# A streaming encoder trunk on eight cores: the gate block ahead of the out projection, v ahead of the conv statistics, and the first tile's conv behind all input blocks

### What is the reference?

```python
def layer(x, conv_hist, w_in, a_ln_g, a_ln_b, a_ws, a_bias, b_conv_w, b_conv_b,
          b_ln_g, b_ln_b, w_out, post_ln_g, post_ln_b):
    h = jnp.einsum('bsd,de->bse', x, w_in)               # 1024 -> 6 blocks of 512
    u, v, ga, bv, bg, gb = jnp.split(h, ...)
    u = jax.nn.gelu(u, approximate=False)
    v = layer_norm(jax.nn.gelu(v, approximate=False), a_ln_g, a_ln_b)
    y_a = u * spatial_gating(v, a_ws, a_bias) * jax.nn.silu(ga)   # 128-position chunks, 8 heads
    a = bv * jax.nn.sigmoid(bg)
    c, new_hist = depthwise_causal_conv(conv_hist, a, b_conv_w, b_conv_b)   # width 31
    y_b = jax.nn.silu(layer_norm(c, b_ln_g, b_ln_b)) * jax.nn.silu(gb)
    y = jnp.einsum('bse,ed->bsd', jnp.concatenate([y_a, y_b], axis=-1), w_out)
    x_new = layer_norm(ALPHA * x + y, post_ln_g, post_ln_b)
    return x_new, new_hist, v
```

### What was edited?

The gb block moves from behind the conv to in front of the out projection of the tile before. In all tiles but the first, v moves in front of the statistics of the conv output, and VectorE does the statistics of v ahead of the reciprocal root of the conv's variance, and the shift for v behind it. In the first tile the order is bg, bv, gb, v, u, bt, ga, conv, statistics, sgu, and the loads of the second tile's xT and of o0 and o1 are issued once the first shuffle has landed; xT of the first tile is loaded ahead of bg. Two scratch operands of the bias are kept in other buffers. Functions of ScalarE and VectorE are split so that their parts follow the order of TensorE.

```diff
--- before.py
+++ after.py
@@ -129,23 +129,29 @@
             pb.add((n, "bg", m), "A")
         for m in range(4):
             pb.add((n, "bv", m), "D")
+        for m in range(4):
+            pb.add((n, "gb", m), "A")
         if n:
             ring_out(units[n - 1])
-        for m in range(4):
-            pb.add((n, "conv", m), "A")
-        for m in range(4):
-            pb.add((n, "gb", m), "A")
-        pb.add((n, "mean", 0), "A")
-        pb.add((n, "sq", 0), "D")
+            for m in range(4):
+                pb.add((n, "conv", m), "A")
         for j in range(un.nj):
             pb.add((n, "v", j), "A")
+        if n:
+            pb.add((n, "mean", 0), "A")
+            pb.add((n, "sq", 0), "D")
         for m in range(4):
             pb.add((n, "u", m), "A")
+        if n == 0:
+            for l in range(DEPTH):
+                pb.add(("bt", l), "D")
         for m in range(4):
             pb.add((n, "ga", m), "A")
         if n == 0:
-            for l in range(DEPTH):
-                pb.add(("bt", l), "D")
+            for m in range(4):
+                pb.add((n, "conv", m), "A")
+            pb.add((n, "mean", 0), "A")
+            pb.add((n, "sq", 0), "D")
         for m in range(4):
             pb.add((n, "sgu", m), "D")
     ring_out(units[-1])
@@ -245,8 +251,8 @@
         agc, cbc, bgc, bbc = (lambda l, m: cvec[:, l, 0, m:m + 1]), (lambda l, m: cvec[:, l, 1, m:m + 1]), \
             (lambda l, m: cvec[:, l, 2, m:m + 1]), (lambda l, m: cvec[:, l, 3, m:m + 1])
         tril_f = mean_sb[:, 0:128]
-        avb_f = [sgb[:, l, :] for l in range(DEPTH)]
-        vbb = [vn[:, l, :] for l in range(DEPTH)]
+        avb_f = [cT[:, l, :] for l in range(DEPTH)]
+        vbb = [csq[:, l, :] for l in range(DEPTH)]
         junk = nt_a[:].bitcast(BF16).rearrange("p (b t) -> p b t", t=TT)
         half = lambda t, h: t[:, 2 * h:2 * h + 2, :].rearrange("p m t -> p (m t)").bitcast(F32)
         tmpd = [half(cbf, 0), half(cbf, 1), half(csq, 0), half(csq, 1)]
@@ -381,16 +387,21 @@
                 e.wait_ge(*xT_ready(n))
                 pe_in_block(e, un, "bg")
                 pe_in_block(e, un, "bv")
+                pe_in_block(e, un, "gb")
                 if n:
                     pe_out(e, units[n - 1])
-                pe_conv(e, un)
-                pe_in_block(e, un, "gb")
-                pe_stats(e, un)
-                pe_v(e, un)
-                pe_in_block(e, un, "u")
-                pe_in_block(e, un, "ga")
-                if n == 0:
+                    pe_conv(e, un)
+                    pe_v(e, un)
+                    pe_stats(e, un)
+                    pe_in_block(e, un, "u")
+                    pe_in_block(e, un, "ga")
+                else:
+                    pe_v(e, un)
+                    pe_in_block(e, un, "u")
                     pe_bias(e)
+                    pe_in_block(e, un, "ga")
+                    pe_conv(e, un)
+                    pe_stats(e, un)
                 pe_sgu(e, un)
             pe_out(e, units[-1])
...
-        def act_unit(e, un):
...
+        def act_gb(e, un):
+            n, T = un.n, un.T
             if n:
-                act_out(e, units[n - 1])
                 e.wait_ge(s_yb, 4 * n)
+            for m in range(4):
+                key = (n, "gb", m)
+                e.wait_ge(s_grp, pb.full(key))
+                e.activation(out=sgb[:, m, 0:T], in_=bank(key)[:, 0:T], func=AF.Silu).then_inc(s_ev["A"], 1)
...
+        def act_conv(e, un):
+            n, l, T = un.n, un.layer, un.T
+            if n:
                 e.wait_ge(s_ya, 4 * n)
             else:
                 e.wait_ge(s_vec, 16)
-                e.wait_ge(s_vbb, DEPTH)
+                e.wait_ge(s_grp, pb.full(("bt", DEPTH - 1)))
...
+
+        def act_mean(e, un):
...
+        def act_v(e, un):
+            n, PT = un.n, un.pt
             e.wait_ge(s_ev["D"], pb.empty((n, "bv", 3)))
-            for j in range(nj):
...
+        def act_vn(e, un):
+            n, l, PT = un.n, un.layer, un.pt
             e.wait_ge(s_vsh, n + 1)
-            if n == 0:
-                e.wait_ge(s_grp, pb.full(("bt", DEPTH - 1)))
-            for j in range(nj):
+            for j in range(un.nj):
...
+
+        def act_unit(e, un):
+            n = un.n
+            act_bg(e, un)
+            act_gb(e, un)
+            if n:
+                act_out(e, units[n - 1])
+                act_conv(e, un)
+                act_v(e, un)
+                act_mean(e, un)
+                act_u(e, un)
+                act_vn(e, un)
+                act_ga(e, un)
+            else:
+                act_v(e, un)
+                act_u(e, un)
+                act_vn(e, un)
+                act_ga(e, un)
+                act_conv(e, un)
+                act_mean(e, un)
             act_cs(e, un)
...
-        def dve_vstats(e, un):
...
+
+        def dve_vshift(e, un):
+            n, nj, PT = un.n, un.nj, un.pt
...
@@ -639,15 +692,18 @@
                     e.wait_ge(s_grp, pb.full((n - 1, "conv", 3)))
                     dve_wst(e, 1)
                 dve_bv(e, un)
-                if n == 0:
-                    dve_bias_operands(e)
                 if n:
                     dve_out(e, units[n - 1])
-                dve_rstd(e, un)
-                dve_vstats(e, un)
+                    dve_vbn(e, un)
+                    dve_rstd(e, un)
+                    dve_vshift(e, un)
+                else:
+                    dve_bias_operands(e)
+                    dve_vbn(e, un)
+                    dve_vshift(e, un)
+                    dve_bias(e)
+                    dve_rstd(e, un)
                 dve_cnorm(e, un)
-                if n == 0:
-                    dve_bias(e)
                 dve_sgu(e, un)
                 dve_yb(e, un)
             dve_out(e, units[-1])
@@ -732,21 +788,26 @@
                 e.tensor_tensor(out=yT[:, m, 0:T], in0=tmpd[m][:, 0:T], in1=tTt[:, m, 0:T], op=ALU.mult).then_inc(s_ya, 1)
 
         def pool_program(e):
+            pool_xT(e, 0)
             pool_weight(e, 0, "bg")
-            pool_xT(e, 0)
             pool_weight(e, 0, "bv")
             e.memset(mhalf[:], -0.5).then_inc(s_mh, 1)
             pool_hist(e, units[0])
             pool_weight(e, 0, "gb")
             for l in range(DEPTH):
                 e.dma_start(out=WmT[l][:], in_=a_wsT[l]).then_inc(s_wm, 16)
-            for b in ["v", "u", "ga", "o0", "o1"]:
+            for b in ["v", "u", "ga"]:
                 pool_weight(e, 0, b)
             e.wait_ge(s_mh, 1)
             for un in units:
                 n = un.n
+                if n == 0:
+                    e.wait_ge(s_sb, SB[1])
                 if n + 1 < LU:
                     pool_xT(e, n + 1)
+                if n == 0:
+                    pool_weight(e, 0, "o0")
+                    pool_weight(e, 0, "o1")
                 if n == LU - 1:
                     pool_weight(e, 1, "bg")
                     pool_weight(e, 1, "bv")
```

More of the change, by code:

```diff
@@ L414, in act_out, with act_bg @@
                                  accum_out=pst[:PT, j, 1, n2:n2 + 1]).then_inc(s_sq, 1)
-        def act_unit(e, un):
-            n, l, T, nj, PT = un.n, un.layer, un.T, un.nj, un.pt
+        def act_bg(e, un):
+            n, T = un.n, un.T
             for m in range(4):
@@ L452, in act_unit, with act_u @@
                 e.activation(out=tmpa[j][:PT, :], in_=bank(key)[:PT, :], func=AF.Gelu).then_inc(s_ev["A"], 1)
+        def act_u(e, un):
+            n, T = un.n, un.T
             for m in range(4):
@@ L469, in act_unit, with act_ga @@
                 e.wait_ge(s_vf, l + 1)
+        def act_ga(e, un):
+            n, T = un.n, un.T
             e.wait_ge(s_vn, J[n + 1])
@@ L600, in dve_rstd, with dve_vbn @@
                 e.scalar_tensor_tensor(out=y, in0=ta, scalar=1.5, in1=y, op0=ALU.add, op1=ALU.mult).then_inc(s_rs, 1)
-        def dve_vstats(e, un):
+        def dve_vbn(e, un):
             n, nj, PT = un.n, un.nj, un.pt
```

### Where does the old version spend its time?

The page is one execution under the profiler, slowest core; times in us unless marked ns, Lnnn a source line. Parts: engine busy times, 40 slices in busy tenths (PEclk is TensorE's granted clock), DMA queues, the critical chain, the costliest instruction groups (busy, mean ns, idle before and its releaser), DMA issues.

```text
span 2421.0 us, 43188 instructions; the slowest of 8 cores (2386.4 to 2421.0 us)
## 1 busy us (share of the span) xinstructions
PE 2155.7 (89%) x14512; PEld 1003.9 (41%) x14512; DVE 1381.8 (57%) x2167; ACT 1092.7 (45%) x2007; POOL 862.9 (36%) x1269
## 2 busy tenths in 40 slices
PE   2599999999589999999858999999985999999995
PEld 1244444444234444444323444444433444444442
DVE  2256665666435566666553566666663566656665
ACT  0244445555234444555424544545442555544453
POOL 1044433443304443334232334343331234333344
PEclk8799999999689999999978999999997999999998
DMA  9554454444435545445896444443324334434430
GB/s 172 125 132 114 119 127 114 123 125 128 93 95 142 120 114 123 114 122 140 188 76 172 115 116 126 124 124 91 96 73 115 71 105 119 125 107 124 125 108 35
DMA packets 211976, 283.07 MB, mean 117 GB/s; under 512 B 98800, under 2 KB 164720, under 8 KB 207664
## 3 DMA queue, kind: packets, MB, share of 16 engines
q1 hardware_dynamic: 196528, 229.20, 35.9%
q0 software_dynamic: 15232, 51.12, 12.7%
HBM read 140.20 MB, written 85.54 MB: 93 GB/s over the span
## 4 chain that ended last, share of the span: by engine, by line
PE 70%; SPq 18%; DMA 6%; issue 3%; DVE 2%; ACT 0%; POOL 0%; DVEq 0%; POOLq 0%; ACTq 0%
PE pb L285 46%; SPq L815 16%; PE pb L312 10%; PE pb L297 9%; DMA Sb<-a2T 5%; PE pb L323 2%; SPq L803 2%; PE pb L357 1%; DVE a2T L569 1%; DMA xT<-xpT 1%; PE pb L373 1%; DVE yT L522 0%; POOL yT L732 0%; ACT vn L461 0%; ACT cT L402 0%
## 5 line engine op out<-in xcount | busy, mean ns | idle before, releaser
L373 PE MATMUL pb<-w_o,yT 128*128 128x512 bf16 x2080 | 461.1, 383 | 23.8 <-POOL yT L732 23.8
L413 ACT ACTIVATE nt_a<-xres 128x512 bf16<-128x512 f32 (+1 forms) x260 | 162.6, 625 | 602.2 <-DVE xres L542 602.0
L312 PE MATMUL pb<-Sb,Wst 128*32 128x512 bf16 (+1 forms) x4608 | 246.9, 374 | 186.1 <-DMA Sb<-a2T 171.6
L373 PEld LDWEIGHTS pb<-w_o,yT 128*128 128x128 bf16 x2080 | 205.0, 99 | 274.0 <-issue 33.6
L285 PE MATMUL pb<-xT,w_bg 128*128 128x512 bf16 (+1 forms) x1088 | 237.2, 378 | 23.9 <-DMA xT<-xpT 20.5
L312 PEld LDWEIGHTS pb<-Sb,Wst 128*32 128x32 bf16 x4608 | 129.0, 101 | 304.8 <-issue 219.1
L542 DVE SCALAR_TENSOR_TENSOR xres<-xres,pb 128x512 f32<-128x512 f32 (+1 forms) x260 | 173.0, 684 | 142.5 <-PE pb L373 142.4
L582 DVE SCALAR_TENSOR_TENSOR nt_a<-pb,nt_a 128x512 f32<-128x512 f32 (+1 forms) x34 | 22.6, 664 | 386.1 <-ACT nt_a L447 386.1
L728 POOL TENSOR_TENSOR tT<-tT,tmpa 128x512 f32<-128x512 f32 (+1 forms) x136 | 162.2, 1223 | 224.1 <-ACT tmpa L474 224.1
L719 POOL TENSOR_SCALAR sm<-mv 128x4 f32<-128x4 f32 (+1 forms) x34 | 7.9, 233 | 657.0 <-DVE mv L608 657.0
L528 DVE SCALAR_TENSOR_TENSOR xres<-xres,psc,pg 128x1024 f32<-128x1024 f32 x130 | 167.5, 1288 | 123.6 <-POOL prs L705 121.9
(11 more groups left out here) (86 smaller groups left out, 2835.2 us busy)
## 6 DMA issues: line engine op xcount, KB each, us to landing
Sb<-a2T SPq DMA_DIRECT2D x512, 135.0 KB, 3.3
xres<-xp SPq DMA_DIRECT2D x64, 512.0 KB, 7.3
x1f<-xres SPq DMA_DIRECT2D x64, 512.0 KB, 4.1
xres<-x1f SPq DMA_DIRECT2D x64, 512.0 KB, 5.7
yp<-xres SPq DMA_DIRECT2D x64, 512.0 KB, 3.0
xT<-xpT POOLq DMA_DIRECT2D x16, 1024.0 KB, 8.3
x1b<-xres POOLq DMA_DIRECT2D x64, 256.0 KB, 4.8
w_o<-wb POOLq DMA_DIRECT2D x4, 1024.0 KB, 36.9
```

Of the source, the lines that this page charges most:

```text
L312: ins = e.matmul(bank(key)[32 * g:32 * g + 32, c0:c0 + w], lhsT=Wst[:, 4 * m + g, mm, :], rhs=Sv[:, 4 * m + g, s, 4 * mm:4 * mm + w], star ...
L373: ins = e.matmul(bank(key)[:un.pt, :], lhsT=yT[:, k, 128 * j:128 * j + un.pt], rhs=W["o0" if n2 == 0 else "o1"][:, k, :], start=(k == 0), ...
L413: e.activation(out=junk[:PT, n2, :], in_=xres[j][:PT, 512 * n2:512 * n2 + 512], func=AF.Square, accum_out=pst[:PT, j, 1, n2:n2 + 1]).then_ ...
```

### How fast was the old version?

| what | before |
|---|---|
| time, median of 3 runs | 2425.71 us (2419.46 to 2428.13) |
| profiled execution: its own time | 2422.72 us |
| profiled execution: span of the slowest core (7) | 2421.0 us |
| spans of the eight cores | 2386.4 to 2421.0 us |
| mean granted TensorE clock of the cores | 0.951 to 0.958 |
| TensorE matmul busy | 2155.7 us (89%) |
| VectorE / ScalarE / GpSimd busy | 1381.8 / 1092.7 / 862.9 us |
| chain that ended last, share by engine | PE 70%, SPq 18%, DMA 6%, issue 3%, DVE 2% |

### What was expected?

TensorE's 171.6 us of waits for the conv input's shuffle were taken as what the change acts on: 42 (start) + 65 (tiles) + 7 (boundary) + 8 (convs) = 122 us, less 9 us; predicted 2313 us, range 2292 to 2342.

### What happened to the run time?

Change in run time: -5.0%.

| what | before | after |
|---|---|---|
| time, median | 2423.8 us (4 runs, 2419.46 to 2428.13) | 2306.6 us (4 runs, 2286.76 to 2314.56) |
| ratio after / before | | 0.9504, 95% interval 0.9439 to 0.957 |
| span of the slowest core in the profiled execution | 2421.0 us (core 7) | 2312.8 us (core 4) |
| same core 7 in both profiled executions | 2421.0 us | 2287.9 us |
| TensorE matmul busy, slowest core | 2155.7 us (89%) | 2160.8 us (93%) |

The account below looks back on a forecast made before the run.

Parts of the forecast that it names:

- the start: First tile: gb, v, u and ga fill TensorE's 49.93 us wait for the shuffle; net gain about 42 us.
- the tiles: Every other tile: gb before the out projection gives the shuffle 7.1 us more cover; 65 us of waits taken as covered.
- the layer boundary: Behind the layer boundary: the single 41.4 us wait for the shuffle shrinks by one block, 7 us.
- 65 us of covered waits: Tiles outside start and boundary: of 80.3 us in 32 waits for the shuffle, 65 us were taken as covered.
- 8 us of slower convs: Convs behind a wait take 8.78 us, against 7.08 us at full rate; some 8 us come back where waits vanish.
- 9 us for new waits: Tiles: 9 us taken off because VectorE's 6.9 us reciprocal root now stands between the v statistics and the shift.
- The 80.3 us of waits: The other 32 waits for the shuffle, without start and boundary, taken as 2.5 us each on average.
- the new chain behind the shuffle: First tile: v statistics wait for the shuffle, then vn, four Silu, conv evictions, statistics; about 5 to 10 us idle TensorE.
- The strongest way to be slower: rstd ahead of the v shift delays vn and sgu 4 us in 33 tiles, start gain lost: 2440 us; slower 0.03.

### Why was the prediction right, and where its steps missed?

The forecast was 2313 us in a range of 2292 to 2342 us; 2306.6 us was measured. The main cause was named rightly: in the kernel before, TensorE had waited 171.6 us for the shuffle of the conv input, and with gb in front of the out projection and the first conv behind all input blocks 26.4 us of that were left. The new order of the tiles alone took 3.94% off, the new start alone 1.03%, and the whole change 4.96%. But that the sum came within 7 us is in part luck. Against core 7 in both traces, the start was priced 14 us too high, the tiles 9 us too high and the layer boundary 43 us too low, together 20 us too low, which would have put the kernel at the lower edge of the stated range; a stretch of slow clock that was not foreseen brought it back. The one execution without that stretch took 2286.8 us, which is below the range.

**The main cause of the gain.** In the kernel before, each tile's shuffle was hidden by the out projection alone (13.98 us), which was 0.6 to 2.6 us too short in a regular tile and 7 to 11 us around the short tiles. The gb block adds 7.1 us of cover. Regular tiles now take 65.2 us each, without a wait, against 66.3 to 67.3 us on average in the stages of the same core. With the tiles alone in the new order, and the old start, the kernel took 2321.1 us against 2421.1 us of the kernel before.

**The step that was mis-sized most: the layer boundary.** It was priced at one block, 7 us off a wait of 41.4 us. That takes the wait for one that only more cover shortens, and most of it was a place in a queue. The load of the next tile's transposed xT stood ahead of the shuffle on the SyncE queue and held it 49.6 us on the slowest core, 33.1 to 38.5 us on three others and 12.7 to 14.3 us on the remaining four. With that load moved behind the shuffle in the kernel before, and nothing else, the wait fell to 5.8 us on that core and the kernel took 1.3% (31 us) less. In the kernel after, the load held the queue 23.2 us on the slowest core, and the wait was 1.7 us. The two tiles at the boundary took 185.0 us before and 134.7 us after on core 7, 50 us, the largest single item. On the four cores that were held briefly before, the gain there was 13 to 16 us.

Why the load holds the queue for 20 to 28 us on every core of the kernels with gb in front, and for up to 50 us on some cores with the old order of the tiles, is open. The traces narrow it. In the kernel before, the loads of gb, v, u and ga leave at the same distances from it on all eight cores (22.2, 8.4 and 6.6 us ahead, 0.3 us behind), on those held 13 us and on those held 50 us, so these distances alone do not decide it. What differs is the neighbour: of each pair of cores (0 and 1, 2 and 3, 4 and 5, 6 and 7) the one that reached the boundary earlier, each counted from its own first instruction, was held long (33.1 to 49.6 us) and the later one 12.7 to 14.3 us. With the start alone changed it was so again in all four pairs, 31.1 to 45.4 us against 13.6 to 14.7 us. This speaks for something that the two cores of a pair share; no run tried it.

**The tiles gave less than was forecast.** The forecast was 65 us of covered waits and 8 us of slower convs, less 9 us for new waits, 64 us in all; outside the start and the boundary core 7 became 55 us faster. The 80.3 us of waits were taken as 2.5 us each on average. But 27 of the 32 waits together were 36.4 us, and all of these went; the other five, four of them at the short tiles and one in the last tile of layer 0, were 43.9 us, and 24.7 us of these were left: the short tiles still wait 6.9 and 8.1 us, and the tile behind each 3.9 and 4.2 us. So 55.6 us were covered and not 65.

The 9 us were taken off because VectorE now has 6.9 us of reciprocal root between the statistics of v and the shift. They were not lost: no wait of a full tile goes back to it. What is new in each tile are 0.2 us ahead of v (5.2 us in 32 pieces).

**The start gained less than was forecast.** The forecast was 42 us; the stage up to the end of the second tile became 28 us shorter on core 7, and 33 to 38 us on the three other cores that kept the full clock. The forecast had the shuffle landed at 60 to 68 us, and GpSimd was released by it at 72.5 us. It had 5 to 10 us of idle TensorE for the new chain behind the shuffle, and there were 8.9 us ahead of the conv's statistics and 5.5 us ahead of bv, and another 5.7 us for the weights of v. With the v statistics of the first tile made ahead of GpSimd's wait, the first of them fell to 2.1 us and the second tile ended 7 us earlier, so that this wait was part of the loss; the wait ahead of bv stayed.

**The strongest way to be slower did not come.** It was a delay of 4 us of vn in each tile, with the gain of the start lost, priced at 2440 us. By the forecast's own terms it would be more, since 33 times 4 us and the 42 us of the start come on top of 2313 us, less the 9 us already taken off, some 2480 us. The tile did hang on a chain of this kind, but on the conv's evictions: with the statistics of the conv output in front of v again, TensorE waited 3.9 us in a tile, then ran at half the clock for some 4 us, and the kernel took 2481.0 us, more than the 2421.1 us of the kernel before. In the kernel before, gb stood between the conv and its statistics and covered the evictions. So moving v is not an extra of the change: without it, moving gb makes the kernel slower.

**What brought the sum back.** The profiled core 7 ended 133 us earlier than before. But four cores (0, 1, 4 and 5) were granted 0.81 of the clock for a stretch near the start, core 4 from some 115 to 275 us, and the slowest of them ended at 2312.8 us, 24.9 us behind core 7. Of four executions three had cores at a mean clock of 0.960 to 0.965 beside others at 0.971 to 0.976; the one without such cores took 2286.8 us. The blocks of 32 matmuls took 8.58 us there instead of 7.07 us, so neither 1.2 nor 2.4 GHz but a value between the two. The Trainium skill, "TensorE: Matmul & The Clock Gate", section "Part 1: The HAM clock gate", tells of a peak-current limit at 13/16 of the clock, for a whole die while three or more of its cores run dense matmuls. The figure, 0.81, agrees with this trace; the extent does not. Two cores of each die had it and two did not, and it ended at about 225 us (cores 0 and 1) and 275 us (cores 4 and 5) while the matmuls went on as densely as before, with all eight cores at 1.00 for hundreds of microseconds afterwards. The measurement decides. In every trace that has such a stretch it came and went for both cores of a pair together, and in the two other executions the slow cores by their mean clock were one pair (2 and 3, 6 and 7); what starts and ends it is open.

### What carries over to other kernels?

A wait for a transfer may be a place in the queue: look at what the issuing queue did just before, and how long that held it, before pricing the wait in bytes. When a block is moved in front to cover one wait, ask what it had covered where it stood, and put something else there; the gb block had hidden the evictions of the conv, and without v in its place the change would have cost 2.5% instead of saving 5%. A slowest core's time may hide that other cores wait elsewhere: compare the same core in both traces, stage by stage. An average of waits hides which kind they are: 27 small waits went to the last, and five long ones kept more than half of their time.

### What did the runs show of the hardware that was not expected?

- A transposed load issued on the SyncE queue held the transfers behind it. It took 4.4 us in the median, and 12.7 to 49.6 us on the eight cores of the kernel before where it was issued beside the weight loads of layer 1; of each pair of neighbouring cores one was held long and the other 12.7 to 14.3 us. With the shuffle ahead of it, and so issued some 33 us later, it held the queue 4.6 us on core 7.
- A pause of 3.9 us in each tile cost 6.4 us a tile (71.6 against 65.2 us): the 2.5 us beyond the pause are matmuls at a granted clock of 0.50 behind it, 1.91 us instead of 1.03 us for four of them.
- The stretch at 0.81 of the clock, on two cores of each die and for some 160 us within the first four tiles, put these cores 12 to 25 us behind core 7. It showed also with the statistics in front of v again, for some 110 us, on six cores at once and later on the other two. It showed in none of the profiled executions of the kernels with only the tiles, only the start, the transposed load behind the shuffle, or the earlier v statistics. Of the kernel with only the tiles, one execution that was not profiled had cores 0 and 1 at a mean clock of 0.955 and 0.957 beside 0.962 to 0.967, and took 2335.3 us instead of 2321 us.
